# Four-layer transformer block kernel: other GpSimd and TensorE orders near each attention's end, dummy matmuls at the start, a variance kept in SBUF

### What does this kernel compute?

```python
def rms_norm(x, gain):
    xf = x.astype(jnp.float32)
    y = xf * lax.rsqrt(jnp.mean(xf * xf, axis=-1, keepdims=True) + NORM_EPS)
    return (y * gain.astype(jnp.float32)).astype(x.dtype)

def conv_ffn(h, w_gu, conv_w, conv_b, w_down):
    a, u = jnp.split(h @ w_gu, 2, axis=-1)
    a = causal_depthwise_conv(a, conv_w, conv_b)
    return (jax.nn.silu(a) * u) @ w_down

# swa_mixer
    o = banded_attention(q, k, v, SWA_WINDOW, sinks.reshape(g, r))
    return from_q_groups(o) @ w_o + b_o

# second_block, one layer
        h = layer_norm(DEEPNORM_ALPHA * h + y, ln1_g[i], ln1_b[i])
        f = conv_ffn_2(h, ffn_w_in[i], ffn_conv_w[i], ffn_conv_b[i], ffn_w_out[i])
        h = layer_norm(DEEPNORM_ALPHA * h + f, ln2_g[i], ln2_b[i])
```

### What was edited?

GpSimd's order is changed in three attentions. In "diff", the splits of the last two ring chunks move: the first of them behind three `out_rest`, the second from ahead of `scale(7, 0)` to behind the wait for `m_mixed` of 8. The start of `out_rest(0)` is now released by `q_lo` and `out_hi`, no longer by `chunk_used`. In "swa", some `out_rest` and the products that use them move to later maps, and the split of map 15 stands ahead of `out_rest(5)`. In "nsa", the first two output tiles move from map 25 to 26 and a split moves to the head of map 28. VectorE's place for some `turned_rest` moves in "nsa". The layer norm's variance goes through `WK[:, 5]` in SBUF between its two steps, where it went through PSUM. At the start TensorE does 80 dummy matmuls of 128 columns before the first norm's sums and 40 between those sums and the first projection.

```diff
--- before.py
+++ after.py
@@ -137,13 +137,13 @@
 ORDER = {"nsa": NSA_ORDER, "swa": SWA_ORDER}
 
 
-OUT_AT = {"nsa": {25: (0, 1), 27: (2, 3), 28: (4,), 29: (5,), 30: (6,)}, "swa": {11: (0,), 12: (1,), 13: (2, 3), 14: (4, 5), 16: (6,)}}
-REST_AT = {"nsa": OUT_AT["nsa"], "swa": {12: (0,), 13: (1, 2), 14: (3, 4), 15: (5,)}}
+OUT_AT = {"nsa": {26: (0, 1), 27: (2, 3), 28: (4,), 29: (5,), 30: (6,)}, "swa": {12: (0, 1), 13: (2, 3), 14: (4, 5), 16: (6,)}}
+REST_AT = {"nsa": OUT_AT["nsa"], "swa": {13: (0, 1, 2), 14: (3, 4), 15: (5,)}}
 
 
 OUT_PIECES = {"nsa": {27: ((0, 1, (0,)),), 28: ((1, 3, (0,)),), 29: ((3, 5, (0,)),), 30: ((5, 6, (0,)),),
                       31: ((0, 4, (1,)),), 32: ((4, 6, (1,)),), 33: ((6, 7, (0, 1)),)},
-              "swa": {13: ((0, 1, (0, 1)),), 14: ((1, 2, (0, 1)),), 15: ((2, 4, (0, 1)),), 16: ((4, 6, (0, 1)),),
+              "swa": {14: ((0, 2, (0, 1)),), 15: ((2, 4, (0, 1)),), 16: ((4, 6, (0, 1)),),
                       17: ((0, 6, (2,)),)}}
 
 
@@ -705,27 +705,24 @@
                         cosines_k(u + 1)
                         split(c, c + 1)
                         cosines_q(u + 1)
-                        if u == 6:
-                            squares_rest(u - 1)
                         scale(u, 0)
                         k_rest(u + 1, c + 1)
-                        if 0 < u < 6:
+                        if u:
                             squares_rest(u - 1)
                         if u < 6:
                             pool.wait_ge(m_mixed, u + 1)
                             split(c + 1, c + 3)
                         c += 3
-                    pool.wait_ge(chunk_used, q["proj_chunk"] + 24)
-                    out_rest(0)
+                    pool.wait_ge(q_lo, before("q_lo", kind) + 8)
+                    for t in range(3):
+                        out_rest(t)
                     split(last - 2, last - 1)
-                    out_rest(1)
-                    out_rest(2)
-                    split(last - 1, last)
                     scale(7, 0)
                     out_rest(3)
                     out_rest(4)
                     squares_rest(6)
                     pool.wait_ge(m_mixed, 8)
+                    split(last - 1, last)
                     split_spare(n, kind)
                     out_rest(5)
                     squares_rest(7)
@@ -789,20 +786,17 @@
                 if nsa:
                     split(q["proj_chunk"] + 3, c)
                 else:
-                    split(q["proj_chunk"] + 3, c)
+                    split(q["proj_chunk"] + 3, q["proj_chunk"] + 4)
                     cosines(0)
-                    pool.wait_ge(q_lo, before("q_lo", kind) + 1)
-                    split(c, c + 1)
+                    split(q["proj_chunk"] + 4, c + 1)
                 for m in range(8 * per):
                     u, i = divmod(m, per)
-                    if nsa and i == 0 and u < 7:
+                    if nsa and i == 0:
                         split(c + u, c + u + 1)
                     if nsa and i == cmp_step(u) + 1:
                         scale_cmp(u)
                     if u < 7 and i == (2 if nsa else 0):
                         cosines(u + 1)
-                        if not nsa and m == 12:
-                            out_rest(0)
                         add_sines(u + 1)
                     if u < 7 and i == (3 if nsa else 1):
                         rest_q(u + 1, m)
@@ -810,12 +804,10 @@
                         split(c + u + 1, c + u + 2)
                     if nsa or i == 0:
                         scale(m)
-                    for t in REST_AT[kind].get(m, ()) if nsa or m > 12 else ():
-                        out_rest(t)
                     if not nsa and m == 15:
                         split(c + 7, c + 8)
-                    if nsa and m == 28:
-                        split(c + 7, c + 8)
+                    for t in REST_AT[kind].get(m, ()):
+                        out_rest(t)
                     if nsa and m == 31:
                         split(c + 8, c + 9)
                 if not nsa:
@@ -885,6 +877,11 @@
 
                 for _ in range(n):
                     pe.matmul(PS[:, bank, 0:3 * P], IDR[:], MSK[:].rearrange("p a b -> p (a b)"), start=True, stop=True)
+
+            def warm(n):
+
+                for _ in range(n):
+                    pe.matmul(PS[:, 7, 0:P], ONE_R[:], ONE_R[:], start=True, stop=True)
 
             def first_sums(k):
 
@@ -1156,11 +1153,9 @@
                 for m in range(8 * per + 2):
                     if m < 8 * per:
                         scores(m)
-                    if 2 <= m < 8 * per and ng == 3:
+                    if m >= 2 and ng == 3:
                         turn(m - 2, (2,))
                     fill(m)
-                    if m >= 8 * per and ng == 3:
-                        turn(m - 2, (2,))
                     if m == 2:
                         pe.wait_ge(mv_lo, before("mv_lo", kind) + 4 if nsa else 1)
                     if m >= 2:
@@ -1485,9 +1480,12 @@
                     c += per_half
 
             pe.wait_ge(ones_ready, 1)
+            warm(80)
             for n, q in enumerate(layers):
                 kn = 2 * n
                 norm(kn)
+                if n == 0:
+                    warm(40)
                 if q["kind"] in MERGED:
                     merged(n, q, kn)
                 else:
@@ -2129,9 +2127,9 @@
                 if kind == "ln":
                     dve.wait_ge(mean_squared, k - 4)
                     dve.wait_ge(summed, k + 1)
-                    own.link(dve.scalar_tensor_tensor(out=PS[:, 3], in0=WK[:, 0], scalar=-1.0, in1=PS[:, 4],
+                    own.link(dve.scalar_tensor_tensor(out=WK[:, 5], in0=WK[:, 0], scalar=-1.0, in1=PS[:, 4],
                                                       op0=ALU.mult, op1=ALU.add))
-                    dve.tensor_scalar(WK[:, 5], PS[:, 3], 0.0, None, ALU.max).then_inc(variances, 1)
+                    dve.tensor_scalar(WK[:, 5], WK[:, 5], 0.0, None, ALU.max).then_inc(variances, 1)
                 if k in LATE:
                     dve.wait_ge(scale_ready, k + 1)
                     return
@@ -2301,7 +2299,7 @@
 
                     b = m % 2
                     for s, places in enumerate(steps):
-                        if s == (1 if m % per == 2 else 2) and m >= 2 and ng == 3:
+                        if s == 2 and m >= 2:
                             turned_rest(m - 2, (2,))
                         dve.wait_ge(m_scores, before("m_scores", kind) + ns * m + s + 1)
                         for t, a in places:
```

### What does the profiler show before the change?

How to read it: one execution, slowest core, us unless ns; L and a number is a source line. 1 busy time by engine, 2 the same in 40 slices (tenths; PEclk the granted TensorE clock), 3 DMA queues, 4 the chain that set the end, 5 groups by cost and what they waited for, 6 DMA issues and landing times.

```text
span 2576.8 us, 33950 instructions
## 1 busy us (share of the span) xinstructions
PE 2487.9 (97%) x11886; PEld 2076.9 (81%) x11886; DVE 1331.3 (52%) x1935; ACT 802.9 (31%) x1718; POOL 1804.3 (70%) x1589
## 2 busy tenths in 40 slices
PE   7989999999999999999999999999999999999997
PEld 5878888888878888888878877888878887788886
DVE  7677755666027666663178765444125445544312
ACT  3366743111017731110055633111015553311101
POOL 7856777666667776667688987666666657766664
PEclk9999999999999999999999999999999999999999
DMA  4300012223321033332222212233322121233322
GB/s 143 115 26 25 26 41 98 94 94 97 98 81 59 26 106 98 98 97 94 97 75 66 70 54 76 95 98 98 98 82 75 58 75 63 76 98 98 98 96 76
DMA packets 58116, 208.60 MB, mean 81 GB/s; under 512 B 6496, under 2 KB 6752, under 8 KB 58016
## 3 DMA queue, kind: packets, MB, share of 16 engines
q1 hardware_dynamic: 57744, 206.88, 24.6%
q10 hardware_dynamic: 272, 0.39, 0.0%
HBM read 205.09 MB, written 2.16 MB: 80 GB/s over the span
## 4 chain that ended last, share of the span: by engine, by line
PE 79%; DVE 9%; POOL 6%; ACT 4%; issue 1%; DMA 1%; ACTq 0%; DVEq 0%; SPq 0%; POOLq 0%
PE PS L854 24%; PE PS L856 23%; PE PS L855 23%; POOL WL L589 2%; POOL WH L587 1%; DVE NM L2308 1%; DVE PC L2553 1%; DVE GTL L2365 1%; ACT GP L1673 1%; PE PS L1037 1%; PE PS L1240 1%; DVE NM L2315 1%; PE PS L990 1%; DMA raw<-stream 1%; PE PS L1052 1%
## 5 line engine op out<-in xcount | busy, mean ns | idle before, releaser
L589 POOL TENSOR_TENSOR WL<-raw,WH 128x1024 fp32r<-128x1024 f32 x380 | 922.6, 2428 | 31.7
L854 PE MATMUL PS<-HH,WH 128*128 128x512 f32 x2272 | 901.4, 397 | 26.1 <-DVE HL L2142 16.4
L856 PE MATMUL PS<-HH,WL 128*128 128x512 f32 x2272 | 891.2, 392 | 0.0
L855 PE MATMUL PS<-HL,WH 128*128 128x512 f32 x2272 | 890.9, 392 | 0.0
L854 PEld LDWEIGHTS PS<-HH,WH 128*128 128x128 f32 x2272 | 430.7, 190 | 124.6 <-issue 26.4
L856 PEld LDWEIGHTS PS<-HH,WL 128*128 128x128 f32 x2272 | 429.9, 189 | 91.1
L855 PEld LDWEIGHTS PS<-HL,WH 128*128 128x128 f32 x2272 | 431.0, 190 | 86.4 <-issue 1.0
L586 POOL TENSOR_TENSOR WH<-raw,SC 128x32 fp32r<-128x32 f32 x380 | 112.4, 296 | 501.7 <-DMA raw<-stream 485.7
L587 POOL TENSOR_SCALAR WH<-raw 128x992 fp32r<-128x992 f32 x380 | 407.5, 1072 | 0.0
L854 PE MATMUL PS<-GH,WH 128*128 (+1 forms) x704 | 275.8, 392 | 0.0
L855 PE MATMUL PS<-GL,WH 128*128 (+1 forms) x704 | 274.2, 390 | 0.0
(11 more groups left out here) (352 smaller groups left out, 3447.9 us busy)
## 6 DMA issues: line engine op xcount, KB each, us to landing
raw<-stream SPq DMA_DIRECT2D x380, 512.0 KB, 3.6
X<-x SPq DMA_DIRECT2D x4, 512.0 KB, 5.1
out<-X SPq DMA_DIRECT2D x8, 256.0 KB, 2.1
PR<-params SPq DMA_DIRECT2D x1, 536.0 KB, 8.4
spare_raw_nsa<-stream SPq DMA_DIRECT2D x1, 512.0 KB, 3.7
spare_raw_swa<-stream SPq DMA_DIRECT2D x1, 512.0 KB, 4.5
spare_raw_diff<-stream SPq DMA_DIRECT2D x1, 512.0 KB, 4.6
spare_raw_fox<-stream SPq DMA_DIRECT2D x1, 512.0 KB, 4.7
```

The source lines that it names most:

```text
L589: pool.tensor_tensor(WL[:, w], raw[:, w], hi.bitcast(F32), ALU.subtract).then_inc(chunk_split, 1)
L854: pe.matmul(to, h, his[k], start=start and k == 0, stop=False)
L855: pe.matmul(to, h, los[k], start=False, stop=False)
L856: last = pe.matmul(to, l, his[k], start=False, stop=stop and k == n_k - 1)
```

### What were the times without the change?

| | before |
|---|---|
| median of 3 runs | 2578.59 us (2578.26 to 2580.37) |
| the profiled execution's own time | 2578.59 us |
| its span | 2576.8 us |
| mean granted TensorE clock | 0.991 |
| PE busy | 2487.9 us, 97% of the span |
| GpSimd busy | 1804.3 us, 70% |
| VectorE busy | 1331.3 us, 52% |
| ScalarE busy | 802.9 us, 31% |
| chain that ended last, TensorE's share | 79% |

### What did the forecast say?

TensorE, busy 97% of the span, was taken as the bound, so only its waits and slow start could change. 2578.6 - 3.5 - 1.0 + 2.6 + 1.5 = 2578.2 us; predicted 2578.0 us, range 2573.0 to 2583.0.

### What happened to the run time?

Slower: a run takes 0.58% more time than it did.

The change made the kernel slower: 2593.8 us in the median of 5 runs (2591.98 to 2594.3), against 2578.31 us before. The ratio is 1.0058, with a 95% interval of 1.0045 to 1.007, so 11.6 to 18 us. The profiled execution's span went from 2576.8 to 2592.0 us.

What follows compares the result with a forecast made beforehand.

Steps and rivals of the forecast that it cites:

- the start: Kernel start, first sums and projection matmuls: dummies warm the clock, 3.5 us taken off; 4.5 us on the fast side.
- The dummy matmuls run while TensorE would idle: Kernel start: the added dummy matmuls fill only TensorE's idle time, so no cost was counted for them.
- The sums could save up to 1.9 us more, if the clock survives: First sums, 3.96 us in all: up to 1.9 us saved if the clock survives idling between first dummies and 12.0 us.
- Some 13 matmuls save 0.20 us each: First projection matmuls, one per 0.43 us until about 25 us: a warm clock saves 2.6 us.
- The layer norm: Variance's second step, 0.70 us from PSUM, might take half from SBUF; four norms give 0 to 1.4 us, 1.0 taken off.
- The end of "diff": Third output chunk's split starts only after the last mix, at 1503.97; TensorE waits from 1505.1 to about 1507.7, 2.6 us added.
- "swa" and "nsa", 1.5 us for both: A 3.7 us split ahead of the sixth output tile in "swa" and a scaling in "nsa", which had slack; 1.5 us added.

### Why was the prediction wrong?

The forecast was no difference (2578.0 us, 2573 to 2583); the kernel took 2593.8 us, 15.5 us more. The main cause, and the largest single part, is the queue of 80 dummy matmuls ahead of the first norm's sums: with both sets of dummies alone the kernel took 2583.85 us against 2578.22 (+5.6 us), and with 40 instead of 80 ahead of the sums 2577.7 us against 2578.74. Term by term, the prediction had -3.5 us for the start, -1.0 for the norms, +2.6 for "diff" and +1.5 for the other two attentions; the runs and traces have +5.6, +1.8, +2.5 to 3.4 and +5.6.

**"The dummy matmuls run while TensorE would idle": false, and the step that failed.** The prediction never sized the 80 dummies. Each took 0.213 us from start to start, 17.3 us in all, from 1.25 to 18.6 us, and the sums, whose last input was ready at 11.1 us, queued behind them on the same engine. They began at 18.37 us, 6.4 us later than in the trace before. The 40 dummies behind the sums overran too, by 0.6 us in this trace and 1.4 us with the dummies alone: the first product's inputs were there at 25.7 us. Every one of these dummies loads its own 128 x 128 weights (80 weight loads stand beside the 80 matmuls), and TensorE stayed at 1.2 GHz. The trace before had the price. In "diff", at 2.4 GHz, these matmuls of 128 columns, each on new weights, start 0.11 us apart:

```profile
1495.23 0.28 PE L1268 MATMUL PS<-MTL,MV 128*128 128x128 f32 x1
1495.34 0.27 PE L1269 MATMUL PS<-MTH,MV 128*128 128x128 f32 x1
1495.45 0.34 PE L1267 MATMUL PS<-MTH,MV 128*128 128x256 f32 x1
```

Twice that for the lower clock, 80 times, is 17.6 us. The Trainium skill, in "TensorE: Matmul & The Clock Gate", section "Wait — 56ns, not 53.3ns?", gives 106.7 ns from start to start for 128 columns on a cold array. This case's trace does not agree for such fp32r dummies, it has 213 ns, and the trace decides.

**"The sums could save up to 1.9 us more, if the clock survives": no.** There was no full clock to survive. 17.3 us of dummies did not raise it: the sums took 3.7 us from first start to last end after as before (the prediction had added two overlapping rows to 3.96), and the granted clock came to 2.4 GHz at 22.0 us, when the two fp32 sums had run back to back; from then on the dummies behind them started 0.11 us apart.

**"Some 13 matmuls save 0.20 us each": right as a mechanism, but not a gain for the kernel.** The first products did go at one per 0.23 us, and the delay shrank from 6.8 us at the first three-part product to 4.4 at the fifth. Then TensorE met GpSimd's split of the third weight chunk: GpSimd makes the low half of the sixth tile behind it, and 1.5 us went back to waiting. With 40 dummies ahead the sums did not have to wait, and the products were 3.3 us ahead of before at 21.5 us (1.9 us ahead of four other kernels without dummies, whose sums also started earlier than before's). After 1.8 us of that same wait and a fall of the clock they stood 0.25 us behind before at 31 us. So even without the overrun the start was worth nothing that shows (0.9996, 0.9986 to 1.0005), where the prediction took 3.5 us off.

**The layer norm: wrong sign.** The prediction took 1.0 us off for a second step of the variance that reads SBUF and no longer PSUM. It took longer in all four norms:

```profile
L2132 DVE TENSOR_SCALAR WK<-WK x4: 1060/1084/1364, 1569.0 to 2579.1; 128x512 f32<-128x512 f32 x4
```

Before, with its input in PSUM, it was

```profile
L2134 DVE TENSOR_SCALAR WK<-PS x4: 691/691/691, 1552.7 to 2564.3; 128x512 f32<-128x512 f32 x4
```

The four together give 4.6 us against 2.8, so 1.8 us more on the chain instead of 1.0 less. What it meets is GpSimd's centring of `X`, which starts a moment earlier:

```profile
1568.50 1.29 POOL L618 TENSOR_TENSOR X<-X,WK 128x512 f32<-128x512 f32 x1 [0.24 <-ACT WK L1538]
...
1568.99 1.08 DVE L2132 TENSOR_SCALAR WK<-WK 128x512 f32<-128x512 f32 x1
```

GpSimd's instruction ends at 1569.79, VectorE's at 1570.07. In all four norms the VectorE step ends 0.28 to 0.29 us behind the end of GpSimd's, whether it had waited 0.8 or 1.1 us. That pattern is one of waiting for GpSimd to finish and then running fast. The trace before already had it, in two steps of the same operation and shape, SBUF to SBUF, outside the norms:

```profile
1181.40 0.43 DVE L2736 TENSOR_SCALAR WK<-WK 128x512 f32<-128x512 f32 x1
...
1184.74 2.50 DVE L2740 TENSOR_SCALAR WK<-WK 128x512 f32<-128x512 f32 x1
```

```profile
1182.10 0.56 POOL L586 TENSOR_TENSOR WH<-raw,SC 128x32 fp32r<-128x32 f32 x1 [1.48 <-DMA raw<-stream]
1182.63 1.54 POOL L587 TENSOR_SCALAR WH<-raw 128x992 fp32r<-128x992 f32 x1
1184.25 2.71 POOL L589 TENSOR_TENSOR WL<-raw,WH 128x1024 fp32r<-128x1024 f32 x1
```

The first ran while GpSimd was idle. The second started within the last GpSimd instruction shown and ended 0.29 us behind it. In the eight traces of this case, the line of the second takes 0.43 us the five times that GpSimd is idle as it starts and 2.50 us the three times that it is not. So SBUF as input would have saved 0.26 us a norm, just about the prediction's 1.0 us for four, had GpSimd been idle there. The norm's change was not run by itself. The Trainium skill says the same of the port pair, in "SBUF — State Buffer", section "SBUF: two separate sides": it "is an **exclusive lock**, not a bandwidth split", taken by a VectorE operation in a two-port mode or by a GpSimd operation for the whole instruction. By that section the trace agrees. With its input in PSUM the step ran 0.69 us beside the same GpSimd work, four times out of four.

**The end of "diff": the wait was right, in place and size.** The prediction had TensorE wait for the third chunk's split from 1505.1 to 1507.7 us, 2.6 us. The trace after has 2.69 us of idle time just there, and with that one split moved the kernel took 2581.26 us against 2578.74 (+2.5 us), with the whole "diff" order 2581.44 against 2578.22 (+3.2 us). That the sum fits so well is in part luck: the prediction counted neither the 0.3 to 0.9 us of wait for the last mix that goes away nor the fall of the clock right behind the idle stretch, which costs the products 1.6 us in all three traces with that split moved and comes in none of the five without.

**"swa" and "nsa", 1.5 us for both: too small.** After the change the products lose 2.7 us at the end of "swa" and 2.9 us at that of "nsa". In "swa" the prediction saw the split ahead of the sixth tile (1.43 us of idle time up to 898.6 us), but not that the first output products moved away from a map in which TensorE has nothing else: it now idles 2.35 us up to 877.4 us until a low half of the probabilities comes. In "nsa" TensorE waits 2.4 us for the first output tiles, whose high halves ScalarE now writes a map later, and waits 1.25 and 1.13 us in the last two maps, where the third group's transposes now stand ahead of the products that used to cover the wait for their bank; some of what it waited for before is gone in exchange. As times these two parts are not shown: alone they took 2580.76 us (1.0005, 0.9995 to 1.0015) and 2579.21 us (1.0004, 0.9994 to 1.0014), both against 2578.22. They are read from traces.

**What the parts make together.** From the traces: 6.0 (start) + 2.9 ("nsa") + 2.7 ("swa") + 3.4 ("diff") + 1.8 (norms) = 16.8 us, against 15.2 us in the span; the rest lies where the clock fell in one trace and not in the other. The four parts run alone add 0.38% (9.8 us) by their ratios, and 12.4 us by their medians, with the norms' 1.8 us on top; each ratio's interval is about 0.1% wide to either side, so this neither proves nor refutes that they simply add. That the attentions lost time only because the schedule was shifted and the clock fell in other places does not hold for "diff": its idle stretch is there with nothing else changed, at 1.001 (1.0001 to 1.002). As times of the other two it stays open. The clock's records, which begin where it first rises, hold 48.4 us at 1.2 GHz before and 46.2 us after.

### What carries over to other kernels?

Size filler work like real work: count times pace at the clock that holds while it runs, and end it before the input of the work behind it is ready; it queues on the same engine and can't be overtaken. When TensorE runs 97% busy, an earlier or faster stretch is only worth what the engine that feeds it can follow, and a split moved behind a late event shows as idle time where TensorE wants the chunk next, and can bring a fall of the clock behind it. On the chain, a VectorE step between SBUF and SBUF beside GpSimd work can be slower than the same step out of PSUM; look in the trace for steps of the same form with GpSimd idle and busy. And compare the start of a trace with that of more than one other: here the one trace before was 1.1 us late.

### What did the runs show that I had not expected?

- 80 fp32r dummies of 128 columns, back to back for 17.3 us with a weight load each, left TensorE at 1.2 GHz (0.213 us apart). Behind the two fp32 sums of 512 columns it was at 2.4 GHz (dummies 0.11 us apart): at once in the change's trace and with 40 dummies ahead, and some eight dummies later where the dummies were the only change. Without dummies it rose only at 22.5 to 25.0 us in four of five traces.
- The same VectorE step on 128 x 512 floats, beside GpSimd, took 0.69 us from PSUM and 1.06 to 1.36 us from SBUF. From SBUF with GpSimd idle such a step took 0.43 us, and 2.50 us when it started within a longer GpSimd instruction.
- In all three traces in which TensorE idled 2.4 to 2.7 us behind the last transposes of "diff", its clock fell right behind (0.95 granted from 1500 to 1535 us); in the five others it stayed at 1.00.
- Between single traces of nearly the same kernel, the time at 1.2 GHz differs by up to 15 us (36.9 to 52.3 us), so that a part of 2 us can vanish in one span.
